# First layer's step sizes outside the weight stream, in four column groups, and row sums of x by tokens

## What was changed

The step-size columns leave the weight stream: 32 columns of the weight are loaded by themselves, scaled by the norm weight on GpSimd, and multiplied in full precision with the turned x, block by block into four groups of 32 rows of one bank (two blocks to each group). VectorE multiplies the bank by rstd, and four small matmuls fold the four groups. The weight stream has one tile less; the first tile is now half of group 0's z. The turn of the step sizes and the copy to tokT move from group 0 to the start of group 1. The squares of the first norm are summed on ScalarE along the rows of x as loaded, and the root is spread by four matmuls of 128 columns. In the first block's row, all high parts come before the low parts.

```diff
--- before.py
+++ after.py
@@ plan @@
-    add("ssm", w["ssm_in"], [(0, SDT0, 32), (32, SDT0 - 96, 96)], whole)
+    add("ssm", w["ssm_in"], [(0, 0, P)], whole)
     for g in range(SG):
         add("ssm", w["ssm_in"], [(0, SI + g * UC, UC)], whole)
         add("ssm", w["ssm_in"], [(0, SB0 + g * P, P), (P, SC0 + g * P, P)], whole)
-        add("ssm", w["ssm_in"], [(0, g * UC, UC)], whole)
+        add("ssm", w["ssm_in"], [(0, g * UC, UC)] if g else [(0, P, P)], whole)
...
-    ssm0 = phases["ssm"][2] + 1
+    def ssm_tile(g, j):
+        return phases["ssm"][2] + ((1, 2, 3, 4, 0, 5)[j] if g == 0 else 6 * g + j)
@@ SyncE, at q == HALVES @@
+                    sp.dma_start(dtw[:, :, :], ssm_w_in[0][:, SDT0:SDT0 + SH].rearrange("(k p) n -> p k n", p=P)
+                                 ).then_inc(dtw_landed, 16)
@@ GpSimd, at q == HALVES @@
+                    pool.tensor_tensor(dtw[:, :, :], dtw[:, :, :], prm[:, P_PRE:P_PRE + KT].unsqueeze(2).to_broadcast([P, KT, SH]),
+                                       ALU.mult).then_inc(dtw_scaled, 1)
@@ TensorE, granules: the first row k = 0 of the first phase @@
+                        if name == "ssm" and k == 0:
+                            for u in part:
+                                pe.wait_ge(early_hi, place[u, 0] + 1)
+                                for m, t in enumerate(units[u].tiles):
+                                    pe.matmul(gp[t % 4][:, :], weights_at(u, k)[0][:, m * P:(m + 1) * P], hi(k), start=True,
+                                              stop=False)
+                            for u in part:
+                                pe.wait_ge(early_split, place[u, 0] + 1)
+                                for m, t in enumerate(units[u].tiles):
+                                    pe.matmul(gp[t % 4][:, :], weights_at(u, k)[1][:, m * P:(m + 1) * P], hi(k), start=False,
+                                              stop=False)
@@ TensorE, new functions and where they are called @@
+            def spread_x_root():
+                pe.wait_ge(x_root, 1)
+                for c in range(NCH):
+                    mm = pe.matmul(mp[3][:, c * P:(c + 1) * P], root[:, X_ROOT + c:X_ROOT + c + 1].to_broadcast([P, P]), ident,
+                                   start=True, stop=True)
+                mm.then_inc(sum_ready, 1)
+                def group_dt():
+                    pe.wait_ge(dtw_scaled, 1)
+                    for k in range(0, KT, NCH):
+                        for b in range(NCH):
+                            mm = pe.matmul(mp[1][b * SH:(b + 1) * SH, :], dtw[:, k + b, :], xT[:, k + b, :],
+                                           start=k == 0, stop=k + NCH == KT)
+                    mm.then_inc(dt_grouped, 1)
+                def fold_dt():
+                    pe.wait_ge(pick_made, 1)
+                    pe.wait_ge(dt_scaled, 1)
+                    for c in range(NCH):
+                        mm = pe.matmul(mp[2][c * SH:(c + 1) * SH, 0:P], pick[:, :].bitcast(F32),
+                                       dt_sum[:, c * P:(c + 1) * P], start=True, stop=True)
+                    mm.then_inc(dt_folded, 1)
                 run(gran, 6)
-                sum_squares(pre_round[0])
+                spread_x_root()
+                group_dt()
...
                         if g == 0:
                             if slot == 3:
                                 turn_late()
-                            if slot == 5:
-                                turn_dt()
                             return
                         p = g - 1
                         if slot == 0:
+                            if p == 0:
+                                turn_dt()
                             turn_x_b(p)
...
-                        if g < SG and (g or slot > 1):
+                        if g == 0 and slot == 2:
+                            run(gran, 1)
+                            fold_dt()
+                            run(gran, 1)
+                        elif g < SG and (g or slot in (3, 5)):
                             run(gran, 1 if (g, slot) == (1, 1) else 2)
                         mix(slot)
@@ ScalarE @@
+            def square_x(i, chunks):
+                act.wait_ge(in_landed[i], 16)
+                for c in chunks:
+                    at = X_SQ + 4 * i + c
...
+                    ins = act.activation(sq[:, c // 2, c % 2 * 2 * P:(c % 2 + 1) * 2 * P], xin[:, c, i * 2 * P:(i + 1) * 2 * P], ACT.Square,
+                                         accum_out=root[:, at:at + 1])
...
+            def pre_norm_of_x():
+                for k in range(KT):
+                    high_of_x(0, k)
+                    if k == 0:
+                        early_high(0, range(1, EARLY))
+                    square_x(k // 2, range(3, 4) if k % 2 else range(0, 3))
+                    if k == 0:
+                        early_high(1)
+                act.wait_ge(x_squares, 1)
+                step(act.activation(root[:, X_LOG:X_LOG + NCH], root[:, X_SUM:X_SUM + NCH], ACT.Ln, bias=eps_col[:, 0:1],
+                                    scale=1.0 / D))
+                after()
+                act.activation(root[:, X_ROOT:X_ROOT + NCH], root[:, X_LOG:X_LOG + NCH], ACT.Exp, scale=-0.5).then_inc(x_root, 1)
+                act.wait_ge(sum_ready, 1)
+                act.activation(rstd[:, :], mp[3][:, :], ACT.Copy).then_inc(rstd_ready, 1)
...
-                tile_taken(act, 0)
-                act.activation(u[:, :], u[:, :], ACT.Identity, bias=hcol[:, 0:1]).then_inc(dt_read, 1)
+                act.wait_ge(prm_turned, 2)
+                step(act.activation(prm[:, 0:P], mp[0][:, 0:P], ACT.Copy))
+                act.activation(prm[:, 2 * P + 16:3 * P], mp[0][:, 2 * P + 16:3 * P], ACT.Copy).then_inc(prm_ready, 1)
+                act.wait_ge(dt_folded, 1)
+                act.activation(u[:, :], mp[2][:, 0:P], ACT.Identity, bias=hcol[:, 0:1]).then_inc(dt_read, 1)
@@ VectorE @@
+            dve.wait_ge(sq_ready, KT)
+            dve.tensor_reduce(root[:, X_SUM:X_SUM + NCH],
+                              root[:, X_SQ:X_SQ + 4 * NCH].rearrange("p (i c) -> p c i", i=4), AX.X, ALU.add).then_inc(x_squares, 1)
...
-                for c in range(NCH):
-                    cols = slice(c * P, (c + 1) * P)
-                    ins = dve.tensor_tensor(u[c * SH:(c + 1) * SH, :], gp[0][0:SH, cols], rstd[0:SH, cols], ALU.mult)
...
+                dve.wait_ge(dt_grouped, 1)
+                dve.tensor_tensor(dt_sum[:, :], mp[1][:, :], rstd[:, :], ALU.mult).then_inc(dt_scaled, 1)
+                take(0, 4)
                 take(0, 0)
                 take(0, 1)
...
                             if slot == 0:
+                                if p == 0:
+                                    dve.wait_ge(dt_turned, 1)
+                                    dve.tensor_copy(tokT[:, :, :, :].rearrange("p i c h -> p (i c h)"),
+                                                    mp[2][:, 0:3 * NCH * SH]).then_inc(tok_ready, 1)
+                                    dve.wait_ge(tok_ready, 1)
                                 scale_x(p, 0)
...
-                        if g < SG - 1 and slot >= 4:
+                        if g < SG - 1 and slot >= (4 if g else 5):
                             take(g, slot)
-                        if g == 0 and slot == 4:
-                            dve.wait_ge(dt_turned, 1)
-                            dve.tensor_copy(tokT[:, :, :, :].rearrange("p i c h -> p (i c h)"),
-                                            mp[2][:, 0:3 * NCH * SH]).then_inc(tok_ready, 1)
-                            dve.wait_ge(tok_ready, 1)
```

More of the change, by code:

```diff
@@ L76 @@
 EARLY = 2
+X_SQ, X_SUM, X_LOG, X_ROOT = 0, 16, 32, 48
 DT_V = 3
@@ L258, in adds_before @@
     def adds_before(r):
-        return sum(KT - 1 - (i in direct) + (i == own_eps) for i in range(r))
+        return sum(KT - 1 - (i in direct) + (i == own_eps) for i in range(1, r))
     with ExitStack() as ctx:
@@ L326, in build @@
         cbm = R.take("m_cbm", [P, NCH, P])
+        g_at = R.at
         G = R.take("m_G", [P, HPG, L])
@@ L333, in build @@
         pick = R.take("m_pick", [P, SH], F32R)
+        R = Region(g_at)
+        dtw = R.take("m_dtw", [P, KT, SH])
+        dt_sum = R.take("m_dt_sum", [P, L])
         R = Region(after_y - 12 * 2048)
@@ L430, in build @@
             "norm_landed", "par_landed", "prm_turned", "x_turned"))
+        x_squares, x_root = sem("x_squares_summed"), sem("x_root_ready")
         pre_landed, late_landed, early_hi = (sem(s) for s in ("pre_norm_landed", "late_par_landed", "early_hi"))
         acs_split, pick_made = sem("acs_split"), sem("pick_made")
+        dtw_landed, dtw_scaled = sem("dtw_landed"), sem("dtw_scaled")
+        dt_grouped, dt_scaled, dt_folded = sem("dt_grouped"), sem("dt_scaled"), sem("dt_folded")
         prm_ready, dt_read, tap_ready, zsilu_ready = (sem(s) for s in (
@@ L651, in _ @@
                     continue
+                if q == HALVES:
+                    pool.wait_ge(dtw_landed, 16)
```

(56 more changed lines are left out.)

## The computation

```python
h = rmsnorm(x, pre_norm[0])
# the projection h @ ssm_w_in gives gates z, x, B, C and 32 step sizes per token
y = mamba2_mixer(h, ssm_w_in[0], ssm_conv_w[0], ssm_conv_b[0], ssm_dt_bias[0],
                 ssm_a_log[0], ssm_d[0], ssm_gate_norm[0], ssm_w_out[0])
x = x + rmsnorm(y, post_norm[0])
```

## The kernel as it stood

| what | value |
|---|---|
| time, median of 3 runs | 1850.15 us (1847.93 to 1851.55) |
| the profiled execution: its time | 1850.2 us |
| the profiled execution: span | 1848.4 us |
| TensorE busy | 1825.0 us (99%) |
| VectorE busy | 1087.1 us (59%) |
| ScalarE busy | 546.3 us (30%) |
| GpSimd busy | 891.8 us (48%) |
| from 29.3 to 62.0 us: TensorE, VectorE busy | 32.70 us, 29.44 us |
| share of the chain that ended last: TensorE, VectorE | 89%, 7% |

### Profiler output for the unedited kernel

The page is one execution under the profiler, slowest core; times in us unless marked ns, Lnnn a source line. Parts: engine busy times, 40 slices in busy tenths (PEclk is TensorE's granted clock), DMA queues, the critical chain, the costliest instruction groups (busy, mean ns, idle before and its releaser), DMA issues.

```text
span 1848.4 us, 25071 instructions
## 1 busy us (share of the span) xinstructions
PE 1825.0 (99%) x9700; PEld 1467.5 (79%) x9700; DVE 1087.1 (59%) x1673; ACT 546.3 (30%) x1014; POOL 891.8 (48%) x900
## 2 busy tenths in 40 slices
PE   9999999999999999999999999999999999999998
PEld 7888888788777787588888888888777788888887
DVE  7888888985887667653333313368988733333212
ACT  4544454513344330331111100235554221111001
POOL 6444444454533445255555555544433555555553
PEclk9999999999999999999999999999999999999999
DMA  9767677676754579588888888875653788888875
GB/s 242 173 148 160 149 152 160 143 177 143 173 118 103 124 161 237 120 194 182 199 192 191 186 193 195 202 172 136 140 124 75 174 187 192 195 197 191 187 165 136
DMA packets 216975, 309.11 MB, mean 167 GB/s; under 512 B 22750, under 2 KB 171418, under 8 KB 216858
## 3 DMA queue, kind: packets, MB, share of 16 engines
q0 software_dynamic: 42624, 147.87, 46.5%
q1 hardware_dynamic: 170970, 155.93, 27.1%
q10 hardware_dynamic: 3264, 3.71, 0.8%
HBM read 153.12 MB, written 2.10 MB: 84 GB/s over the span
## 4 chain that ended last, share of the span: by engine, by line
PE 89%; DVE 7%; issue 1%; ACT 1%; DMA 1%; POOL 0%; SPq 0%; DVEq 0%; POOLq 0%; ACTq 0%
PE gp L785 23%; PE gp L786 22%; PE gp L787 22%; PE gp L757 2%; PE gp L725 2%; PE gp L732 2%; PE gp L726 2%; PE gp L759 2%; PE gp L758 2%; PE mp L1095 1%; PE mp L1198 1%; PE mp L960 1%; PE mp L1059 1%; DMA wl<-stage 1%; PE mp L948 1%
## 5 line engine op out<-in xcount | busy, mean ns | idle before, releaser
L667 POOL TENSOR_SCALAR wh<-stage 128x1024 fp32r<-128x1024 f32 (+2 forms) x298 | 348.4, 1169 | 832.0 <-PE gp L787 676.2
L785 PE MATMUL gp<-hh,wh 128*128 128x512 f32 x1504 | 600.4, 399 | 1.6 <-DMA wl<-stage 1.3
L786 PE MATMUL gp<-hh,wl 128*128 128x512 f32 x1504 | 586.5, 390 | 0.0
L787 PE MATMUL gp<-hl,wh 128*128 128x512 f32 x1472 | 574.6, 390 | 0.0
L673 POOL TENSOR_SCALAR wl<-stage 128x1024 fp32r<-128x1024 f32 (+3 forms) x296 | 350.5, 1184 | 0.0
L785 PEld LDWEIGHTS gp<-hh,wh 128*128 128x128 f32 x1504 | 282.9, 188 | 72.5 <-issue 16.1
L786 PEld LDWEIGHTS gp<-hh,wl 128*128 128x128 f32 x1504 | 283.0, 188 | 57.3 <-issue 1.4
L787 PEld LDWEIGHTS gp<-hl,wh 128*128 128x128 f32 x1472 | 276.7, 188 | 59.1
L676 POOL DMA_DIRECT2D wl<-stage x296 | 262.2, 886 | 94.1 <-POOL wl L673 84.6
L2500 DVE TENSOR_TENSOR val<-gp,rstd 128x512 f32<-128x512 f32 x44 | 30.4, 692 | 205.5 <-PE gp L787 205.5
L2369 DVE TENSOR_TENSOR xT<-gp,xT 128x512 f32<-128x512 f32 x31 | 21.4, 689 | 194.9 <-PE gp L787 189.9
(11 more groups left out here) (387 smaller groups left out, 2761.5 us busy)
## 6 DMA issues: line engine op xcount, KB each, us to landing
wl<-stage POOLq DMA_DIRECT2D x262, 512.0 KB, 5.3
stage<-ffn_w SPq DMA_DIRECT2D x120, 512.0 KB, 4.4
stage<-ssm_w_in SPq DMA_DIRECT2D x32, 512.0 KB, 4.6
stage<-hg_w_in SPq DMA_DIRECT2D x32, 512.0 KB, 4.4
stage<-ssm_w_in SPq DMA_DIRECT2D x32, 256.0 KB, 5.0
stage<-ssm_w_out SPq DMA_DIRECT2D x16, 512.0 KB, 4.1
stage<-att_w_in SPq DMA_DIRECT2D x14, 512.0 KB, 4.8
stage<-cp_w_in SPq DMA_DIRECT2D x12, 512.0 KB, 6.1
```

The lines of the kernel that those rows point to most:

```text
L667: pool.tensor_scalar(wh[:, s, part], stage[:, s, part], 1.0, 1.0, ALU.mult, ALU.mult).then_inc(hi_done, 1)
L785: pe.matmul(bank[:, :], wvh[:, cols], hi(kk), start=start, stop=False)
L786: pe.matmul(bank[:, :], wvl[:, cols], hi(kk), start=False, stop=False)
L787: mm = pe.matmul(bank[:, :], wvh[:, cols], lo(kk), start=False, stop=stop)
```

## Timing with the edit

The edit hardly moved the run time (+0.20%).

The changed kernel takes 1853.81 us, the median of 16 runs (1852.48 to 1855.64), against 1850.08 us before (16 runs, 1847.93 to 1852.12). The ratio is 1.0020, 95% interval 1.0013 to 1.0027: 3.7 us slower. The execution that was profiled took 1855.64 us and is the slowest of its sixteen; its span, 1853.8 us, is 5.4 us above the 1848.4 us of before, so the trace shows somewhat more loss than the medians.

The account below looks back on a forecast made before the run. TensorE, busy 99% of the span, was taken as the bound, its saving becoming a wait for VectorE's copy; 1.0 us later, 1.5 earlier and 0.5 for the clock summed to no change, 1850.0 us, range 1846.0 to 1853.5.

Parts of the forecast that it names:

- a wait at 54 to 59 us for VectorE's copy: Ahead of the turn of B, TensorE waits for VectorE's step-size copy; nearly all of the 5 us saved goes there.
- the credit of 1.5 us for less interference: VectorE's chain before the copy: GpSimd prepares one half-width unit less, so the copy was credited 1.5 us earlier.
- VectorE's copy lets TensorE go 1.0 us later than before: Turn of B: VectorE's copy, now after the last convolution, ends near 60.1 us; TensorE turned B at 59.07 before.
- 0.5 us for a lower clock: TensorE after its new wait: 0.5 us added for a possible lower clock.
- The start: First step-size operation on VectorE: starts no earlier, because the fold stands behind half a weight tile; no time added.
- Some 5 us: TensorE at the turn of x and B: it would come there some 5 us early.
- The four column groups: Eight added full-precision matmuls of 512 columns on TensorE: about 4 us serial, about 1 us if overlapped; 1 us taken.
- The spreading of the root over four matmuls: First norm on TensorE: 0.8 us credited for the shorter norm sum together with the reordered first row.
- The other side: Interference lets go of VectorE, its copy is done by 55 us, TensorE hardly waits: 1846.0 us; chance of faster 0.22.

## Review

### Why the prediction was wrong

The forecast was no change, 1850.0 us, with a range up to 1853.5 us; the kernel took 1853.81 us and is slower by 0.2%.

**The main cause.** TensorE has one weight tile less to do, but the VectorE chain that works out the step sizes, runs the convolutions of group 0 and at last copies the turned step sizes out of the bank did not become shorter; the copy was even put behind one more convolution. TensorE comes to the turn of x 2.8 us earlier but can turn B only at 61.70 us, 2.6 us later than before; in the trace it waits 5.2 us there, and the work behind the wait, at half clock, takes 2.9 us longer. With two of three taps left out on VectorE for three convolutions, the wait was gone, the clock stayed at 1.00 and the changed kernel took 1846.42 us; the kernel before took 1850.11 us with the same taps left out. The change is worth 3.7 us of gain without the wait and pays 7.4 us for the wait and the clock.

**Where the gain goes.** The forecast said that nearly all of what TensorE saves turns into a wait at 54 to 59 us for VectorE's copy. That mechanism was right: the trace has the wait at 55.7 to 61.7 us, in two pieces of 4.3 and 0.9 us. Its larger piece is shown as a wait for ScalarE's activation of the second x tile. ScalarE stands in line there behind a tap that needs VectorE's take at 54.73 us and behind 3.3 us of its own small copies, so this end too hangs on VectorE in part; and without it the turn of B would still have had to wait for VectorE's copy, which ended at 61.55 us.

**The step that failed: the credit of 1.5 us for less interference, and with it the size of the clock.** The sum was: VectorE's copy lets TensorE go 1.0 us later than before; 1.5 us earlier, because GpSimd disturbs VectorE less; 0.5 us for a lower clock. That puts the turn of B at 58.6 us; it started at 61.70 us, 3.1 us later. The credit was off by 2.1 us, the start of the step sizes by 0.8 us, and the clock by another 2.4 us, all to the same side.

- *The start.* The forecast said that the first operation of the step sizes starts no earlier than before, and added nothing for it; it starts later, at 36.17 instead of 35.34 us, because the fold of the four row groups stands behind half a weight tile. With the fold called right behind the parameter rows, that operation started at 34.21 us, B was turned at 59.46 us and the time was 1850.46 us, the old time.
- *The interference.* 1.5 us were credited, since GpSimd has one half-width unit less to prepare. Nothing of it came. From the first step-size operation to the end of the take ahead of the copy, VectorE needs 24.9 us now and 25.5 before, with 1.2 us of work (a take and the old copy) moved out of the stretch: about 0.6 us more for the same work. The work that GpSimd is spared lies ahead of this stretch (27.6 to 31.2 us now, 28.1 to 33.4 us before), where it cannot help: within it GpSimd prepares four weight halves in both kernels, before in two blocks (38.7 to 44.5 and 49.8 to 55.6 us), now in one (40.9 to 52.8 us). A VectorE operation of 128 by 128, which took 0.29 us with the fold called right behind the parameter rows, where GpSimd was idle, took 2.80 us in the changed kernel and ended with GpSimd's pair of operations. No run took GpSimd's work away by itself, so the cause of the slow operations is read from such overlaps. The Trainium skill, SBUF — State Buffer, on its two separate sides, says that GpSimd and certain kinds of VectorE operation share a pair of ports under an exclusive lock: whichever starts first holds it for the whole instruction, and the other blocks. This trace agrees in part: the 2.80 us end with GpSimd's work, but they begin 0.33 us ahead of it and last through two of its operations.
- *The clock.* 0.5 us were added, a guess with no row behind it; the trace shows 2.9 us. With 20 small matmuls put into the wait, B was turned at 61.5 us, the clock stayed at 1.00, and the products behind it came 2.9 us earlier. The median was 1852.02 us, against 1853.81; the intervals of the two ratios to the kernel before overlap, so the times do not fix the clock's share. With the 2.9 us in place of the 0.5 the forecast would have been 1852.4 us, still below the measured time. With all three as the trace has them (1.0 and 0.6 and 0.8 us later, 2.9 us for the clock) the sum is 1855.3 us, close to the 1855.64 us of the profiled execution; the median lies 1.8 us lower.

**How early TensorE arrives.** "Some 5 us" was too much; the turn of x starts 2.8 us earlier (55.23 against 58.0 us). The four column groups were put at about 1 us from a row that I read as two matmuls in 1.02 us. It is one matmul, which the trace records twice. The chain of work has it before, and the eight matmuls of the column groups after:

```profile
29.29 0.86 PE mp L814 x2
```

```profile
29.67 1.85 PE mp L920 x16
```

At full precision 512 columns take 0.86 us. The eight matmuls took 1.85 us, where eight in a row would take 6.9 us (8 times 0.86), so the column groups do overlap, nearly fully. The Trainium skill, TensorE: Matmul & The Clock Gate, part on packing small matmuls, says that matmuls on separate column groups run at the same time. The 1.85 us agree. The spreading of the root over four matmuls, which was to be shorter than the old sum, gained nothing (0.89 us against 0.86). The column groups make 0.85 of the missing 2.2 us. This error cost the forecast little, since a later arrival only shortens the wait.

**The other side.** The way in which the time was to end faster, VectorE's copy done by 55 us, is what leaving out two of three taps for three convolutions nearly made: the copy started at 55.56 us and the time was 1846.42 us, near the 1846.0 us named for it. The changed kernel does not go that way by itself, since nothing in the change makes VectorE's chain shorter.

### What to carry to other kernels

Where one engine is full and another is nearly full beside it, taking work off the first may be worth no more than the slack of the second: follow the second engine's chain up to the first point where the two meet, and shorten or start that chain first (here one call moved by half a tile was worth 3.35 us). Before work that is spared elsewhere is credited to that chain, look whether it lies beside the chain at all. Price a new wait of TensorE twice, for its length and for the slower matmuls behind it (here 5.2 and 2.9 us in the trace). Before a group of records is read as a count of matmuls, count the instructions in the code: a full-precision matmul stands there twice.

### What the runs showed that I had not expected

- The shorter wait was followed by a lower clock too: with the fold called right behind the parameter rows TensorE waited 2.3 us, and the granted clock was 0.71 from 61 to 66 us. In the run with 20 small matmuls in the wait, 0.9 us of waiting was left and the clock stayed at 1.00.
- Eight full-precision matmuls of 32 by 512 in four column groups took 1.85 us, about what two of them take alone (1.72 us).
- Less work for GpSimd did not mean less interference. The unit it was spared lay ahead of VectorE's busy stretch; the four halves within it stayed, only moved together into one block, and VectorE, busy all through it, met all of them.
- The larger part of the wait, 4.3 us, stands in the profile under the name of ScalarE. ScalarE had itself waited for VectorE; with the fold called right behind the parameter rows that part was gone, and what was left ahead of the turn of B, 2.3 us, was put down to VectorE's copy.
